# Computing the first shift partly on TensorE, and reordering the seam between two convolution projections, in a two-layer hybrid decoder kernel

**Trace summary.** How to read it: one execution, slowest core, us unless ns; L and a number is a source line. 1 busy time by engine, 2 the same in 40 slices (tenths; PEclk the granted TensorE clock), 3 DMA queues, 4 the chain that set the end, 5 groups by cost and what they waited for, 6 DMA issues and landing times.

```text
span 1817.9 us, 35165 instructions
## 1 busy us (share of the span) xinstructions
PE 1778.2 (98%) x12231; PEld 1603.5 (88%) x12231; DVE 1472.1 (81%) x2768; ACT 926.9 (51%) x1449; POOL 537.2 (30%) x393
## 2 busy tenths in 40 slices
PE   6999999999999999999998999999999999999998
PEld 6988999999888888888878899999988888888887
DVE  7997789997787988798888778999777798875555
ACT  3344556555555444455555546555555544445444
POOL 1000067877770111000000005677777121100000
PEclk9999999999999999999999999999999999999999
DMA  8998888767765777798855756777766576666652
GB/s 320 330 340 310 269 258 241 195 173 186 177 170 176 244 230 226 273 334 314 312 170 176 265 163 165 182 186 182 188 174 171 169 252 226 221 233 188 193 196 94
DMA packets 148973, 403.27 MB, mean 222 GB/s; under 512 B 50592, under 2 KB 50976, under 8 KB 148256
## 3 DMA queue, kind: packets, MB, share of 16 engines
q1 hardware_dynamic: 105456, 383.16, 62.9%
q0 software_dynamic: 43008, 16.93, 8.2%
q10 hardware_dynamic: 432, 2.23, 0.3%
HBM read 382.20 MB, written 20.05 MB: 221 GB/s over the span
## 4 chain that ended last, share of the span: by engine, by line
PE 93%; DVE 5%; issue 1%; DMA 1%; ACT 1%; SPq 0%; DVEq 0%; ACTq 0%
PE acc L1638 38%; PE ps L1456 31%; PE ps L1473 8%; PE acc L1473 5%; PE ps L1476 4%; PE gp L1588 3%; PE acc L1476 3%; DVE acts L767 2%; PE ps L1430 1%; DVE low L743 1%; PE gp L1577 1%; DMA acts<-w_mod 1%; DVE acts L834 0%; DVE mov L866 0%; PE gp L1392 0%
## 5 line engine op out<-in xcount | busy, mean ns | idle before, releaser
L743 DVE TENSOR_TENSOR low<-raw,high 128x1024 fp32r<-128x1024 f32 x596 | 724.0, 1217 | 256.4 <-ACT high L463 252.4
L463 ACT ACTIVATE high<-raw 128x1024 fp32r<-128x1024 f32 (+1 forms) x569 | 599.4, 1054 | 362.4 <-PE acc L1638 336.1
L428 POOL DMA_INDIRECT table<-added x256 | 463.4, 1810 | 736.4 <-DVE added L986 604.5
L1638 PE MATMUL acc<-high,mov 128*128 128x512 f32 x2048 | 637.0, 390 | 1.9 <-DVE mov L1253 1.7
L1456 PE MATMUL ps<-mov,high 128*128 128x256 f32 x3280 | 595.3, 284 | 6.3 <-issue 2.7
L1456 PEld LDWEIGHTS ps<-mov,high 128*128 128x128 f32 x3280 | 512.4, 192 | 8.2 <-issue 3.8
L1456 PE MATMUL ps<-mov,low 128*128 128x256 f32 x1640 | 464.7, 283 | 0.0
L1638 PEld LDWEIGHTS acc<-high,mov 128*128 128x128 f32 x2048 | 384.4, 188 | 83.2 <-issue 2.9
L1638 PE MATMUL acc<-low,mov 128*128 128x512 f32 x1024 | 398.5, 389 | 0.0
L1456 PEld LDWEIGHTS ps<-mov,low 128*128 128x128 f32 x1640 | 315.4, 192 | 0.0
L1638 PEld LDWEIGHTS acc<-low,mov 128*128 128x128 f32 x1024 | 192.3, 188 | 39.5
(11 more groups left out here) (152 smaller groups left out, 1390.7 us busy)
## 6 DMA issues: line engine op xcount, KB each, us to landing
raw<-up SPq DMA_DIRECT2D x256, 512.0 KB
raw<-down SPq DMA_DIRECT2D x256, 512.0 KB
acts<-w_mod SPq DMA_DIRECT2D x84, 512.0 KB, 5.6
raw<-query SPq DMA_DIRECT2D x32, 512.0 KB
table<-hot SPq DMA_DIRECT2D x32, 512.0 KB, 6.4
raw<-conv_in SPq DMA_DIRECT2D x24, 512.0 KB
mov<-table POOLq DMA_DIRECT2D x96, 128.0 KB, 4.0
acts<-w_mod SPq DMA_DIRECT2D x6, 1024.0 KB, 15.3
```

The source lines that it names most:

```text
L428: nc.gpsimd.indirect_dma_start(table[layer], bass.IndirectOffsetOnAxis(ap=DEST[:, col:col + 1], axis=0), GT0[:, col:col + 1], None, comput ...
L463: nc.scalar.activation(taken_of(n, flat(high[s])), taken_of(n, tile_row(s)), ACT.Copy).then_inc(high_ready, 1)
L743: nc.vector.tensor_tensor(taken_of(n, flat(low[n % RING])), taken_of(n, tile_row(n % RING)), w, ALU.subtract).then_inc(low_ready, 1)
L1638: ins = nc.tensor.matmul(acc[:, b, :], w[:, s, tok], flat(v[s])[:, cols], start=(opening and n == 0), stop=(closing and n == 2), skip_grou ...
```

**Old kernel.**

| | before |
|---|---|
| median of 3 runs | 1820.22 us |
| profiled execution, its own time | 1819.59 us |
| its span in the trace | 1817.9 us |
| TensorE busy, whole span | 98% |
| VectorE busy, whole span | 81% |
| VectorE busy, 46 to 104 us (most of `conv_in`) | 54.95 of 58 us |
| TensorE busy, 46 to 104 us | 57.67 of 58 us |
| TensorE busy, 113 to 140 us (most of `conv_out`) | 22.85 of 27 us |
| VectorE busy, 113 to 140 us | 26.60 of 27 us |
| rate of all transfers, 21 to 32 us | 409 GB/s |
| granted TensorE clock, 0 to 125 us | 1.00 |

**Reference program.**

```python
def modulate(h, shift, scale):
    return h * (1.0 + scale[:, None, :]) + shift[:, None, :]

def short_conv_mixer(h, w_in, conv_w, w_out):
    proj = h @ w_in
    b_gate, c_gate, u = jnp.split(proj, 3, axis=-1)
    v = c_gate * u
    ...
    return (b_gate * conv) @ w_out

c_act = jax.nn.silu(c)
for i in range(DEPTH):
    mod = c_act @ w_mod[i] + b_mod[i]
    sh1, sc1, g1, sh2, sc2, g2 = jnp.split(mod, N_MOD, axis=-1)
    h = modulate(rmsnorm(x, norm1_g[i]), sh1, sc1)
    ...
    x = x + g1[:, None, :] * y
    h = modulate(rmsnorm(x, norm2_g[i]), sh2, sc2)
    x = x + g2[:, None, :] * peer_ffn(h, ...)
```

**Modification.** In the head each block of `w_mod` is a transfer of its own, and tile 0 of `conv_in` comes behind all sixteen instead of ahead of the last two. TensorE multiplies blocks 1, 3 and 5 of the shift by their columns of silu(c) itself (`raw_shift`), accumulating in PSUM; VectorE handles the five others, the last one in two halves, and `sum_shift` adds VectorE's sum to the same accumulation, one half of the channels after the other. VectorE scales `xr` between its blocks. The products of the first two tiles are put in another order, and ScalarE makes four chunks of `mov_h` before it rounds tile 1. TensorE runs zero products (`keep_warm`) at other places. At the seam ScalarE splits Z before it rounds the last tile, and VectorE subtracts tiles 25 and 26 behind the split of Z, not ahead of it; the last block of the second scale moves behind the first residual chunk, the first block of the second shift into `conv_in`.

```diff
-HEAD = [(1, 0, 1), (1, 1, 1), (1, 2, 2), (1, 4, 2), (1, 6, 2), (0, 0, 2), (0, 2, 2), (0, 4, 2), (0, 6, 1), (0, 7, 1)]
+HEAD = [(m, k) for m in (1, 0) for k in range(DC)]
+RAW_K = (1, 3, 5)
...
-            for n, (m, k, ks) in enumerate(HEAD):
+            for n, (m, k) in enumerate(HEAD):
                 if n == 2:
                     sp.dma_start(A[:, 0:DC * T], x_in).then_inc(x_in_s, 16)
-                if n == len(HEAD) - 2:
-                    load(0, "conv_in", 0, 0)
-                sp.dma_start(mhead[:, m, k:k + ks],
-                             w_mod[0, k * P:(k + ks) * P, m * D:(m + 1) * D].rearrange("(k p) n -> p k n", p=P)
+                sp.dma_start(mhead[:, m, k], w_mod[0, k * P:(k + 1) * P, m * D:(m + 1) * D]
                              ).then_inc(mhead_in[n], 16)
...
-            for t in range(1, 32):
+            for t in range(32):
...
+                def first_tile(n):
+                    arrived(1, n)
+                    nc.scalar.activation(flat(high[n]), tile_row(n), ACT.Copy).then_inc(high_ready, 1)
+
                 if k == 0:
-                    for n in range(AHEAD):
-                        arrived(1, n)
-                        nc.scalar.activation(flat(high[n]), tile_row(n), ACT.Copy).then_inc(high_ready, 1)
+                    first_tile(0)
...
-                act.wait_ge(mod_taken, 4 * (2, 4, 6, 6)[k])
+                act.wait_ge(mod_taken, 6 if k == 0 else 4 * (2, 4, 6, 6)[k])
                 for c in range(DC):
+                    if k == 0 and c == DC // 2:
+                        first_tile(1)
+                        act.wait_ge(mod_taken, 8)
                     act.wait_ge(xr_done, DC * k + c + 1)
                     nc.scalar.activation(mov_h[:, c], xr[:, c], ACT.Identity,
                                          bias=shift[:, c:c + 1]).then_inc(mh_done, 1)
+                if k == 0:
+                    first_tile(2)
 
...
-                    for t in range(12):
-                        act.wait_ge(raw_full[(t + AHEAD) % RING], (i * 3 + ((t + AHEAD) // RING + 1)) * 16)
-                        act.wait_ge(product, i * 12 + (n0 + t + AHEAD + 1))
-                        nc.scalar.activation(flat(high[(t + AHEAD) % RING]), tile_row((t + AHEAD) % RING), ACT.Copy
-                                             ).then_inc(high_ready, 1)
-                        if t % 3 == 0:
-                            j = t // 3
-                            act.wait_ge(evac_dve, i * 12 + (2 + t))
-                            act.wait_ge(product, i * 12 + (n0 + t + 1 + RING))
-                            nc.scalar.activation(cs[:, j % 2], ps[:, t % 2, 0:T], ACT.Copy).then_inc(evac_dve, 1)
+                for t in range(3 * DC - 1):
+                    ahead(t // RING, n0, t % RING)
+                    if t % 3 == 0:
+                        act.wait_ge(evac_dve, 2 + t)
+                        act.wait_ge(product, n0 + t + 1 + RING)
+                        nc.scalar.activation(cs[:, t // 3 % 2], ps[:, t % 2, 0:T], ACT.Copy).then_inc(evac_dve, 1)
+                split_z(lambda c: (freed, c + 1), lambda c: (evac_dve, 2 + 3 * (c + 1)))
+                ahead((3 * DC - 1) // RING, n0, (3 * DC - 1) % RING)
...
-                    split_z(lambda c: (freed, c + 1), lambda c: (evac_dve, 2 + 3 * (c + 1)))
...
-            def head_mod(m):
-
-                for n, (block_, k0, ks) in enumerate(HEAD):
-                    if block_ == m:
-                        dve.wait_ge(mhead_in[n], 16)
-                        for k in range(k0, k0 + ks):
-                            link(add_mod(m, mhead[:, m, k], k, k == 0))
-                dve.sem_inc(macc_done, 1)
+            def head_block(m, k, n0=0, n1=D):
+
+                dve.wait_ge(mhead_in[HEAD.index((m, k))], 16)
+                v, c, to = mhead[:, m, k, n0:n1], cact[:, k:k + 1], macc[:, m, n0:n1]
+                if k == 0:
+                    return nc.vector.tensor_scalar(to, v, c, None, ALU.mult)
+                return nc.vector.scalar_tensor_tensor(to, v, c, to, ALU.mult, ALU.add)
+
+            def finish_shift(c0, c1):
+
+                dve.wait_ge(shift_half, c0 // (DC // 2) + 1)
+                nc.vector.tensor_tensor(mod[:, c0:c1], acc[:, c0 // (DC // 2), c0:c1], sm[:, C_BM + c0:C_BM + c1],
+                                        ALU.add).then_inc(mod_taken, 2)
...
                 sums[0] += 1
-                dve.wait_ge(msum_done, sums[0])
+                dve.wait_ge(msum_done, sums[0] - (sums[0] > 2))
...
-                    head_mod(1)
+                    for n in range(DC - 1):
+                        link(head_block(1, n))
+                    head_block(1, DC - 1).then_inc(macc_done, 1)
...
-                    link(nc.vector.memset(vp[:, :, 0:TAPS - 1], 0.0))
+                    link(head_block(0, 0))
                     finish_mod(0, 1, 2)
...
-                for c in range(DC):
-                    if k == 0 and c == 2:
-                        rest_of(0)
-                        shift_last()
-                    scaled(c)
                 if k == 0:
-                    rest_of(1)
-                if k == 2:
-                    rest_of(AT[1, "pool_in"] + 2)
-                if k < 4:
+                    link(head_block(0, 2))
+                    scaled(0)
+                    scaled(1)
+                    link(head_block(0, 4))
+                    for c in range(2, 6):
+                        scaled(c)
+                    link(head_block(0, 6))
+                    for h in range(2):
+                        head_block(0, 7, h * D // 2, (h + 1) * D // 2).then_inc(macc_done, 1)
+                    scaled(6)
+                    scaled(7)
+                    finish_shift(0, DC // 2)
+                    finish_shift(DC // 2, DC)
+                    sums[0] += 1
+                    rest_of(0)
+                    dve.wait_ge(mod_taken, 8)
                     for c in range(DC):
                         rest(c)
-                if k == 0:
+                        if c == 1:
+                            rest_of(1)
+                    link(nc.vector.memset(vp[:, :, 0:TAPS - 1], 0.0))
                     rest_of(2)
+                else:
+                    for c in range(DC):
+                        scaled(c)
+                    if k == 2:
+                        rest_of(AT[1, "pool_in"] + 2)
+                    if k < 4:
+                        for c in range(DC):
+                            rest(c)
...
+            def shift2(c):
+
+                dve.wait_ge(shift2_in[c % 2], (c // 2 + 1) * 16)
+                if c:
+                    dve.wait_ge(shift2_used, c)
+                add_mod(3, mhead[:, 1, c], c, c == 0).then_inc(shift2_used, 1)
+
...
-                    if layer == 0 and c < DC - 1:
+                    if layer or c:
+                        slot(n0 + c)
+                    if layer == 0 and 0 < c < DC - 1:
                         shift2(c)
...
+                    if layer == 0 and c == 0:
+                        slot(n0)
+                        use_mtile(4, DC - 1, DC * 16, 1)
...
-                        p = bank(n0, 3 * j + 1)
+                        if j < DC - 1:
+                            slot(n0 + 3 * j + 1)
+                        dve.wait_ge(product, n0 + 3 * j + 2 + RING)
+                        p = ps[:, (3 * j + 1) % 2, 0:T]
...
-                        slot(n0 + 3 * j + 2)
-                        if j == DC - 1:
-                            split_z(0, DC - 1)
+                        if j < DC - 1:
+                            slot(n0 + 3 * j + 2)
+                        else:
+                            split_z(0, 4)
                         dve.wait_ge(product, n0 + 3 * j + 3 + RING)
                         need(three)
                         nc.vector.tensor_tensor(Z[:, j], ps[:, (3 * j + 2) % 2, 0:T], cv[:, 2],
                                                 ALU.mult).then_inc(evac_dve, 1)
                         if j == DC - 1:
-                            split_z(DC - 1)
-                        use_mtile(4, j, (j + 1) * 16, 1)
-
-                        dve.wait_ge(mtile_used, 2 + 2 * j + 2)
-                        if j == DC - 1:
+                            split_z(4)
+                            slot(n0 + 3 * j + 1)
+                            dve.wait_ge(mtile_used, 2 + 2 * j + 1)
                             quarters(2)
+                            slot(n0 + 3 * j + 2)
+                        else:
+                            use_mtile(4, j, (j + 1) * 16, 1)
+                            dve.wait_ge(mtile_used, 2 + 2 * j + 2)
+                        if j == DC - 4:
+                            shift2(0)
                     residual(AT[0, "conv_out"], 0)
                     norm(1)
...
+            def sum_scale():
+
+                sums[0] += 1
+                for c in range(DC):
+                    ins = nc.tensor.matmul(gp[:, 1, DC + c:DC + c + 1], macc[:, 1, c * P:(c + 1) * P],
```

(116 more changed lines are left out.)

**After the run.** About level: a run takes 0.15% more time than it did.

| | before | after |
|---|---|---|
| median of 20 runs each | 1820.63 us | 1823.34 us |
| ratio after to before | | 1.0015, 95% interval 1.0009 to 1.0021 |
| profiled execution, its own time | 1819.59 us | 1822.20 us |
| its span in the trace | 1817.9 us | 1820.5 us |

The change makes the kernel slower by 0.15%. The forecast was 1815.8 us.

A forecast was written before the change was run, and what follows sets the result against it. Head bound by VectorE, then by the blocks' arrival; conv_out by VectorE; TensorE 98% busy behind the first 140 us. Head 3.4 and seam 1.4 sum to 4.8 us, 1815.4; 0.4 given back for waits: 1815.8 us, range 1813.0 to 1820.0.

The forecast's parts named there:

- The blocks' arrival now limits.: Head: with three blocks (3.9 us) off VectorE, the transfers bind; last block lands at about 28.5, `mov_h` can start at 30.9.
- VectorE done at about 29.8 us.: Head: the last block of the shift lands at about 28.5 us and its two halves take VectorE 1.3 us.
- The same work behind that as before, so the projection begins 3.4 us earlier.: Behind the start of `mov_h`: ScalarE and VectorE have unchanged work, so the projection begins some 3.4 us earlier.
- `conv_in` keeps its length.: In `conv_in`, where TensorE is busy 57.67 of 58 us, the duration stays as before.
- The seam: 1.4 us.: Seam and conv_out: quarters come some 1.3 us earlier, VectorE-bound conv_out loses a 0.74 us block; counted gain 1.4 us.
- The strongest way to the other side: Head: gaps between 22 and 31 us drop TensorE's clock to 0.50, VectorE's longer list delays conv_in: 1822.5 us; slower 0.08.

**Why the prediction was wrong.**

The main cause of the loss is the work that the head gives to TensorE: 24 one-column products on three blocks of the first shift (48 records in the trace), which at the granted clock of 0.50 (1.2 GHz) take 10.24 us, from 22.79 to 33.03. VectorE's last block is done at 30.99; the sum over the partitions starts only behind TensorE's own products, takes 3.31 us for 16 records where the 16 records of the scale's sum had taken 1.95 us at full clock in the same trace, and `mov_h` starts at 35.61 us instead of 34.50. With those products left out, all else of the change kept, the kernel took 1819.1 us, 0.09% less than before (ratio 0.9982 to 1.0000); with half of them 1821.0, the same as before (0.9989 to 1.0008); with all 1823.3, 0.15% more (1.0009 to 1.0021). None and half are not told apart by their times; both are below all. The start of tile 2 of `conv_in` carries through to the end: in all eight traces the execution's time less that start is 1776.1 to 1778.0 us.

Point by point:

- **"The blocks' arrival now limits."** This is the step that failed. I counted 3.9 us off VectorE and put nothing on the account of TensorE, the engine that got the blocks. TensorE's products ended at 33.03 us and limited the head; VectorE waited for no block of the shift. What I had for the steps from VectorE's last block to `mov_h`, 1.1 us, is near the truth where TensorE is free: with the products left out and a clock of 1.00 at the sum it took 0.89 us (31.49 to 32.38), in the change 4.62. At the rate of the same trace at full clock (16 records in 1.95 us) the 48 would take an estimated 5.9 us, and would have ended near 28.6 us, as block 5 landed at 26.6 us in the run with half of the products: off the path. At half the clock they were the path. That the full clock would have been enough is worked out, not run: two zero products ahead of each held the clock to 28.4 us only.
- **VectorE done at about 29.8 us.** Measured 30.99. The three blocks off VectorE gained it just 0.64 us against the kernel before (31.63): six scalings of `xr`, some 0.4 us each, moved from behind the sum to ahead of it, and VectorE waited 0.88 and 0.24 us for the scale's sum and its spread. With all eight blocks on VectorE in that order, it ended at 34.8 us and the kernel took 1823.4 us.
- **"The same work behind that as before, so the projection begins 3.4 us earlier."** From the start of `mov_h` to tile 2 of `conv_in` it took 10.49 us instead of 7.94, where the first two tiles, which VectorE had bound, were bound by TensorE: they took 8.39 us, up to 43 us at a clock of 0.50. Together with `mov_h` that is tile 2 at 46.10 us instead of 42.44. In the trace with only half the short products the first tiles still took 8.38 us, most of it at the low clock. How much of that shows in the times is open: without the products, a kernel with a full clock at the sum took the same time as one with half, but in both the clock was 0.50 in a part of the first tiles. No run kept it at 1.00 through them, so what the new order of their products does by itself is not shown. What the runs do show is that the longer executions of a kernel tend to be those with the lower mean clock: of 20 of the change, the three at 0.983 took 1826.4 to 1827.1 us, the one at 0.988 took 1819.0. Where in these executions the clock was lower, no trace tells.
- **`conv_in` keeps its length.** Nearly: 60.73 us from tile 2 on instead of 61.78, mostly since a wait of TensorE for VectorE ahead of tile 3 (0.75 us) is gone. The head's 3.66 us shrink to 2.61 by its end.
- **The seam: 1.4 us.** Measured alone: ratio 0.9997 (0.9988 to 1.0006), 0.3 us in the trace. The quarters do come earlier, by 1.95 us where I said 1.3, and the 0.74 us block that left brings some 0.7 more. But the 1.28 us block and a 1.22 us subtraction moved to behind the first residual chunk, where the same VectorE sets the end of `conv_out`: they take 2.3 us of its path there, for which I had left 0.6 at most (1.3 and 0.74 less the 1.4 counted), and 0.3 of the gain is left.
- **The strongest way to the other side** named the clock and first products at half speed, with 1822.5 us; 1823.34 came. It got a chance of 0.08 though the trace already held a fall to 0.50 behind a stage with gaps. It came near by luck: its reason, gaps in TensorE's work while it waits for blocks, did not occur, as TensorE was busy 10.00 of 10 us; and it missed that the low clock stretches the moved work first.

The Trainium skill, page "TensorE: Matmul & The Clock Gate", section "What's actually happening", says that the throttled clock is the default and that activity releases it. The traces agree in one direction: with 110 zero products in place of the short ones the clock was 1.00 from 23 to 33 us. But the profile's busy time did not foretell the clock: TensorE was busy 10.00 of 10 us with the short products, and the clock stayed at 0.50.

**What to carry to other kernels.**

Work moved to an engine that looks idle has to be priced on that engine at the clock it will have there, and its end set beside that of the engine it left. Here each record of a one-column product came with a weight load of 128 x 128 (48 loads for 48 records, 333 ns each at the low clock), and these products did not keep TensorE's clock up (0.50 from 23 to 33 us). Where they stand in the place of zero products that brought the clock up for the stage behind, that stage ran at the low clock too (0.50 up to 43 us). And a block that is only moved along the same bound engine is not a gain.

**What the runs showed of the hardware.**

In before the records give a granted clock of 1.00 from the start, yet early weight loads of TensorE have the duration of the low clock. Loads of 128 x 128 floats, minimum, median and maximum in ns, first and last start: before at 24.4 us, before from 35.1 us on, and after at the recorded 0.50:

```profile
L1413 PEld LDWEIGHTS gp<-acts,ones x4: 333/333/333, 24.4 to 25.0; 128*128 128x128 f32 x4
```

```profile
L1430 PEld LDWEIGHTS ps<-mov,high x32: 186/188/192, 35.1 to 41.9; 128*128 128x128 f32 x32
```

```profile
L1405 PEld LDWEIGHTS acc<-cact,acts x48: 278/333/338, 22.6 to 32.6; 128*128 128x128 f32 x48
```

The zero products say the same: in before TensorE did 22 of them from 27 to 29 us and 26 from 29 to 31, where 110 zero products at a clock of 1.00 came at 40 in 2 us. So before ran at half clock too up to some 30 us, and the clock rose while its 80 zero products ran, just ahead of the shift's sum: that sum took 1.90 us, the scale's sum at 21.01 us 3.57. In the trace of before the recorded 1.00 ahead of the first fall is thus wrong, and the load times tell it. The 1.00 that the table of the kernel before gives for 0 to 125 us is wrong up to some 30 us. The same page of the Trainium skill, section "Seeing it yourself", warns that the clock's records in a trace can be unreliable, and this trace agrees.
